# Loading one branch's weights behind, not in front of, the last gate weights

## The chip, the cores and the metric

One Trainium2 chip, all 8 cores. Every core runs the same program on its own 128 tokens and the 896 before them, with no communication between cores. The metric is device time in microseconds of the slowest core.

## What is computed

One layer of a hybrid encoder block on x (1, 1024, 1024) in float32. Cut to what matters here:

```python
h = rms_norm(x, g_pre_mix)
p_rwkv, q, k, v, z_ga, z_gb = split(h @ w_in)
y_a = rwkv7_time_mix(p_rwkv, ...)      # recurrence over the tokens, 16 heads
y_b = chunk_attention(q, k, v, rel_bias)
mixed = sigmoid(z_ga) * (y_a @ w_branch_a) + sigmoid(z_gb) * (y_b @ w_branch_b)
x = x + rms_norm(mixed @ w_out, g_post_mix)
x = x + rms_norm(memory_cross_attention(...), g_post_cross)
x = x + rms_norm(swiglu_ffn(...), g_post_ffn)
```

The change concerns three weight matrices of 1024 x 1024: the columns of `w_in` that give z_ga and z_gb (the gates), and `w_branch_b`, the output matrix of the second branch (attention).

## The kernel before

**Tiling.** A core keeps the normalised stream of its 1024-token window on chip and projects it by blocks of 128 output columns, one pair of heads after the other (8 pairs). The function `mix_phase` runs 10 iterations of 18 slots each; in each slot every engine has a hand-written list of steps. Iteration i projects pair i, does the recurrence and the attention of pair i - 1, and the last state steps of pair i - 2. Iteration 8 has no pair left to project. TensorE fills its slots with the gates instead: in slots 0 to 3 the eight units of the first gate (`ga0` to `ga7`), in slots 4 to 7 those of the second (`gb0` to `gb7`), from slot 9 to 16 the sixteen quarters of the second branch's product (`wbl`, `wbr`). Between them stand the state steps (`seq`), the attention's score and transpose steps (`sc`, `pT0`, `pT1`), transposes of the recurrence's operands (`TV`, `TB`, ...), two transposes of the memory tokens (`mT0`, `mT1`) and in slots 9 and 11 two small projections (`l1`, `l2`, line 816).

**Units.** A unit is 512 KB of weights: 256 rows by 512 columns. There are 16 gate units. Units 0 and 1 go to `w_raw`, the two buffers of the projection blocks; units 2 to 9 go to the eight slots of `ring`; units 10 to 15 go to slots 0 to 5 of `ring` again. Each gate unit is read by two float32 matmuls, recorded as four (line 781). Before the load of a unit u from 10 on, SP waits in `load_gate_unit` until unit u - 8 is used (semaphore `g_used`, or the finished product). The second branch has 8 units in a buffer of their own, `b_ring`; TensorE waits once for all eight (`b_in`) and reads them in line 787. The blocks of `l1` and `l2` go to `w_raw`, when units 0 and 1 are used.

**Order.** All these loads are issued by SP, one engine with one queue, in the order of its program: where SP waits, all that stands behind waits too. Before the block of `l1` it issues gate units 0 to 9 (0 and 1 as soon as `w_raw` is free, 2 when the last projection `av` is done), then the eight units of the second branch, then gate units 10 to 15, then the blocks of `l1` and `l2`, then one half of the table of the output gate, and, when `mT1` is done, the other half and the first eight units of the tail. The memory tokens are loaded at the start of the iteration by ScalarE's queue.

**After it.** The tail (`tail_phase`) streams 118 more units through `ring`, each split into two float32r parts by ScalarE (line 191) and the vector engine (line 199) and then multiplied (lines 209 to 211). A unit is loaded when the unit eight before it is split. `ring`, `b_ring` and the split parts lie where the normalised stream lay.

The functions that the diff touches:

Of the kernel before, what the change touches and what calls it, by code (L numbers as in the profile page):

```python
# [92 lines left out]
RAWS, SPLITS = 2, 2  # L93
# [27 lines left out]
GATE_UNITS, B_UNITS = 16, 8  # L121
# [20 lines left out]
RING, SPLIT_RING = 8, 4  # L142
# [28 lines left out]
def load_unit(e, sp, u):  # L171

    if u >= RING:
        if u - RING in WHOLE_UNITS:
            sp.wait_ge(e.u_done, u - RING + 1)
        else:
            sp.wait_ge(e.u_low, SPLIT_UNITS.index(u - RING) + 1)
    f0, f1 = FFN_UNITS
    if f0 <= u < f1:
        sp.dma_start(e.ring[:, u % RING, 0:2 * FN], e.d["ffn_units"][u - f0]).then_inc(e.u_in[u % RING], 16)  # L180
    else:
        sp.dma_start(e.ring[:, u % RING], e.d["units"][u if u < f0 else u - (f1 - f0)]).then_inc(e.u_in[u % RING], 16)
# [150 lines left out]
def skew_bias(e, eng, i):  # L333

    rows_of = bass.AP(tensor=e.ext_d.tensor, offset=2 * i * EXT + P - 1, ap=[[EXT, 2], [-1, P], [1, BAND]])
    eng.dma_start(e.bias_d[2 * i:2 * i + 2], rows_of).then_inc(e.bias_out, 16)
# [134 lines left out]
def mix_phase(e, mix):  # L471
# [96 lines left out]
    def taken_out(eng, name, i):  # L568

        for place in PLACES["yT" if name[:2] == "yT" else name]:  # L570
            eng.wait_ge(emptied[place], counts[place, name, i])

    def product_done(eng, name, i):

        place = PLACES[name][-1]
        eng.wait_ge(filled[place], counts[place, name, i])
# [10 lines left out]
    def gate_home(u):  # L587
        return u if u < RAWS else RAWS + (u - RAWS) % RING

    def gate_unit(u):  # L590

        if u < RAWS:
            return halves(raw[:, u].rearrange("p k n -> p (k n)"))
        return halves(e.ring[:, (u - RAWS) % RING])

    def gate_unit_used(eng, u):

        name, n = ("ga", u) if u < PARTS["ga"] else ("gb", u - PARTS["ga"])
        if n == PARTS[name] - 1:
            product_done(eng, name, PAIRS)  # L600
        else:
            eng.wait_ge(g_used, u + 1 - (name == "gb"))
# [14 lines left out]
    @block.sync  # L617
    def _(sp):
        sp.dma_start(mask[:], d["att_mask"]).then_inc(mask_in, 16)
        def load_gate_unit(u):  # L620
            if u < RAWS:
                product_done(sp, ("aq", "r")[u], PAIRS - 1)
            elif u == RAWS:
                product_done(sp, "av", PAIRS - 1)
            elif u >= RAWS + RING:
                gate_unit_used(sp, u - RING)
            sp.dma_start(gate_unit(u), halves(d["mix_units"][u])).then_inc(g_in[gate_home(u)], 16)

        for b in range(RAWS, BLOCKS):
            if BLOCK_ORDER[b] == ("l1", PAIRS):  # L630
                for u in range(RAWS + RING):
                    load_gate_unit(u)
                for n in range(B_UNITS):
                    sp.dma_start(e.b_ring[:, n], d["mix_units"][GATE_UNITS + 2 * (n % 4) + n // 4]).then_inc(b_in, 16)
                for u in range(RAWS + RING, GATE_UNITS):
                    load_gate_unit(u)
                for u in range(RAWS):
                    gate_unit_used(sp, u)
            before, of = BLOCK_ORDER[b - RAWS]
            if before in WHOLE_BLOCKS:  # L640
                product_done(sp, before, of)
            else:
                sp.wait_ge(w_lo, split_of(before, of) + 1)
            sp.dma_start(raw[:, b % RAWS], d["wblocks"][b]).then_inc(w_in[b % RAWS], 16)
            i = b // len(PAIR_BLOCKS)
            if b % len(PAIR_BLOCKS) == SKEW_AT and i + 1 < PAIRS:
                sp.wait_ge(e.bias_out, 16 * (i + 1))
                skew_bias(e, sp, i + 1)
        product_done(sp, "TV", PAIRS)
        sp.dma_start(gup[0][:], d["gate_up2"][:, 0]).then_inc(gup_in, 16)  # L650
        product_done(sp, "mT1", PAIRS)
        taken_out(sp, "sc", PAIRS)
        sp.dma_start(gup[1], d["gate_up2"][:, 1]).then_inc(gup_in, 16)
        for u in range(RING):

            gate_unit_used(sp, u + 10 if u + 10 < GATE_UNITS else u + RAWS)
            load_unit(e, sp, u)
        product_done(sp, "mT1", PAIRS)
        sp.dma_start(lnb[:], bass.AP(tensor=d["g_rows"].tensor, offset=ROW_LNB * D, ap=[[0, P], [1, D]])).then_inc(rows_in, 16)
        product_done(sp, "F", PAIRS)  # L660
        product_done(sp, "ownF", PAIRS)
        sp.dma_start(e.lnw, bass.AP(tensor=d["g_rows"].tensor, offset=ROW_LNW * D, ap=[[0, P], [1, D]])).then_inc(ln_in, 16)
        for u in range(RING, MIX_LOADED):
            load_unit(e, sp, u)

    @block.gpsimd
    def _(pool):
# [21 lines left out]
        for i in range(ITERATIONS):  # L689
            for slot in range(SLOTS):  # L690
                if i < PAIRS and slot == 16:
                    mask_bias(i)
                for name in steps_at(i, slot):
                    product, _, last = product_of(name)
                    if last and product in SPLIT_NAMES:
                        split_after(product, i)
# [1264 lines left out]
```

## Time and profile before

| | |
|---|---|
| median of 3 runs | 942.59 us (941.71 to 943.62) |
| profiled execution | 942.81 us |
| its longest span (core 4) | 941.0 us |
| its spans of the cores | 927.9 to 941.0 us |
| TensorE matmuls busy, core 4 | 844.2 us (90%) |
| weight loads of TensorE | 668.5 us (71%) |
| vector engine busy | 591.8 us (63%) |
| ScalarE busy | 452.2 us (48%) |
| GpSimd busy | 122.3 us (13%) |
| DMA, mean over the span | 124 GB/s |

The profile is of core 4, the slowest. Its times count from the first instruction of that core, and each other core has its own start. The time of the execution holds 1.8 us around the span. Iteration 8 runs from about 594 to 678 us; the tail follows. An "idle before" names what ended the idle time of an engine. Granted clock 1.00 is 2.4 GHz, 0.50 is 1.2 GHz.

### The profile page before, as it was taken

The page shows a single profiled execution, that of the slowest core. Times are in us where ns is not written, and L with a number is a line of the kernel's source. Part 1 is how long each engine was busy: PE and PEld are TensorE (multiplying, and loading weights), DVE is VectorE, ACT ScalarE, POOL GpSimd, SP SyncE. Part 2 cuts the span into 40 slices and gives each one's busy share as a digit, 9 for nine tenths or more (in the row PEclk, how much of TensorE's full clock was granted, in tenths as well). Part 3 has the DMA queues.
Part 4 walks back from the last instruction along what each step waited for, and adds up shares of the span by engine and source line. Part 5 has one row for each costly group of instructions (what it writes and reads, how often), then busy time and mean ns, then how long its engine had stood idle before and what let it go on. Part 6 is the DMA issues. An engine that isn't in the chain of part 4 may idle for free. (4 is left out here: it accounts for less than half of the span.)

```text
span 941.0 us, 20040 instructions; the slowest of 8 cores (927.9 to 941.0 us)
## 1 busy us (share of the span) xinstructions
PE 844.2 (90%) x8518; PEld 668.5 (71%) x8518; DVE 591.8 (63%) x1134; ACT 452.2 (48%) x664; POOL 122.3 (13%) x53
## 2 busy tenths in 40 slices
PE   1699999999999999999999999969986776699976
PEld 1478789779779779769769769525654665399965
DVE  2615786677677577577577677425384572278865
ACT  5435563463463463454454454243234363277764
POOL 0222312112212212112111111000061000000000
PEclk9899999999999999999999999989987787678878
DMA  8322312202212212112112112695444850379982
GB/s 248 115 76 83 101 49 91 90 29 88 76 44 86 75 49 83 61 54 89 58 51 91 37 51 81 210 335 154 154 121 145 271 180 16 123 236 328 327 332 91
DMA packets 37944, 117.04 MB, mean 124 GB/s; under 512 B 4032, under 2 KB 5072, under 8 KB 37856
## 3 DMA queue, kind: packets, MB, share of 16 engines
q1 hardware_dynamic: 32080, 103.69, 33.4%
q10 hardware_dynamic: 5776, 12.07, 4.2%
q8 instruction: 68, 1.11, 0.6%
q14 instruction: 20, 0.16, 0.1%
HBM read 115.17 MB, written 5.82 MB: 129 GB/s over the span
## 5 line engine op out<-in xcount | busy, mean ns | idle before, releaser
L735 PE MATMUL banks<-act_hi,w_hi 128*128 128x512 f32 (+1 forms) x528 | 204.5, 387 | 7.3 <-PEq L342 6.7
L737 PE MATMUL banks<-act_hi,w_lo 128*128 128x512 f32 (+1 forms) x528 | 187.2, 355 | 0.0
L736 PE MATMUL banks<-act_lo,w_hi 128*128 128x512 f32 (+1 forms) x528 | 186.5, 353 | 0.0
L199 DVE TENSOR_TENSOR unit_lo<-ring,unit_hi 128x704 fp32r<-128x704 f32 (+1 forms) x114 | 124.7, 1098 | 41.2 <-ACT unit_hi L191 38.9
L191 ACT ACTIVATE unit_hi<-ring 128x704 fp32r<-128x704 f32 (+1 forms) x114 | 103.5, 909 | 66.4 <-PE banks L211 52.6
L676 POOL TENSOR_TENSOR w_lo<-w_raw,w_hi 128x1024 fp32r<-128x1024 f32 x31 | 74.5, 2402 | 428.7 <-ACT w_hi L1000 428.7
L735 PEld LDWEIGHTS banks<-act_hi,w_hi 128*128 128x128 f32 x528 | 99.7, 189 | 36.5 <-issue 16.0
L737 PEld LDWEIGHTS banks<-act_hi,w_lo 128*128 128x128 f32 x528 | 99.7, 189 | 11.9
L736 PEld LDWEIGHTS banks<-act_lo,w_hi 128*128 128x128 f32 x528 | 100.0, 189 | 9.9 <-issue 1.9
L1251 DVE SCALAR_TENSOR_TENSOR state<-banks,chunk_decay,chunk_add 128x64 f32<-128x64 f32 x112 | 31.6, 282 | 83.7 <-PE banks L772 83.6
L1373 DVE TENSOR_TENSOR lane_products<-a_lanes,inverse_lanes 128x126 f32<-128x126 f32 (+22 forms) x248 | 77.6, 313 | 5.4
L1375 DVE TENSOR_TENSOR inverse_lanes<-inverse_lanes,lane_products 128x126 f32<-128x126 f32 (+22 forms) x248 | 63.7, 257 | 8.5
L209 PE MATMUL banks<-unit_hi,y_hi 128*128 128x352 f32 (+1 forms) x160 | 61.6, 385 | 6.4 <-DVE y_lo L1809 2.6
L210 PE MATMUL banks<-unit_hi,y_lo 128*128 128x352 f32 (+1 forms) x160 | 59.6, 373 | 0.0
L211 PE MATMUL banks<-unit_lo,y_hi 128*128 128x352 f32 (+1 forms) x160 | 59.4, 371 | 0.0
L772 PEld LDWEIGHTS banks<-state,chunk_map 64*64 64x64 f32 x416 | 20.6, 134 | 44.9 <-issue 43.0
L209 PEld LDWEIGHTS banks<-unit_hi,y_hi 128*128 128x128 f32 x160 | 34.9, 218 | 9.2 <-DVE y_lo L1809 2.8
L1412 DVE TENSOR_TENSOR row<-row,banks 128x1024 f32<-128x1024 f32 x8 | 9.8, 1222 | 48.8 <-PE banks L772 48.8
L1107 ACT ACTIVATE att_v<-banks 128x320 f32<-128x320 f32 x16 | 6.1, 434 | 65.9 <-PE banks L737 65.9
L816 PE MATMUL banks<-h_own,w_raw 128*128 128x129 f32 (+1 forms) x288 | 35.9, 277 | 0.8 <-DVE sig_gate L1246 0.8
L781 PE MATMUL banks<-ring,h_own 128*128 128x512 f32 x56 | 29.0, 646 | 8.4 <-DMA ring<-in_mix_units 8.2
L211 PEld LDWEIGHTS banks<-unit_lo,y_hi 128*128 128x128 f32 x160 | 35.0, 219 | 1.9
(289 smaller groups left out, 1542.0 us busy)
## 6 DMA issues: line engine op xcount, KB each, us to landing
ring<-in_units SPq DMA_DIRECT2D x54, 512.0 KB, 5.3
w_raw<-in_wblocks SPq DMA_DIRECT2D x51, 512.0 KB, 3.9
ring<-in_ffn_units SPq DMA_DIRECT2D x64, 352.0 KB, 6.3
ring<-in_mix_units SPq DMA_DIRECT2D x14, 512.0 KB, 16.4
bias_scratch<-ext_scratch SPq DMA_DIRECT2D x8, 640.0 KB
bias<-bias_scratch ACTq DMA_DIRECT2D x8, 640.0 KB, 4.0
x_tok<-in_x_win SPq DMA_DIRECT2D x8, 512.0 KB, 12.4
b_ring<-in_mix_units SPq DMA_DIRECT2D x8, 512.0 KB, 19.1
```

What stands on the lines that cost most here:

```text
L191: e.nc.scalar.activation(e.u_whi[:, k % SPLIT_RING, 0:width_of(u)], e.ring[:, u % RING, 0:width_of(u)], ACT.Copy).then_inc(e.u_high, 1)
L199: e.nc.vector.tensor_tensor(e.u_wlo[:, k % SPLIT_RING, part], e.ring[:, u % RING, part], e.u_whi[:, k % SPLIT_RING, part].bitcast(F32), AL ...
L209: e.nc.tensor.matmul(to, hi, w_high, start=kt == first, stop=False)
L210: e.nc.tensor.matmul(to, lo, w_high, start=False, stop=False)
L211: last = e.nc.tensor.matmul(to, hi, w_low, start=False, stop=kt == last_kt)
L676: tt(wlo[:, n % SPLITS], loaded(pool, *SPLIT_BLOCKS[n]), whi[:, n % SPLITS].bitcast(F32), ALU.subtract).then_inc(w_lo, 1)
L735: mm(to, whi[:, s, kt], e.hi[:, kt, cols], start=kt == 0, stop=False)
L736: mm(to, whi[:, s, kt], e.lo[:, kt, cols], start=False, stop=False)
L737: last = mm(to, wlo[:, s, kt], e.hi[:, kt, cols], start=False, stop=kt == KT - 1)
L816: last = mm(banks[0][:, tokens], w[:, kt], e.h_own[:, kt, tokens], start=kt == 0, stop=kt == KT - 1)
L1373: tt(W, each(A_lane[:, s, s + 1:], pairs), row, ALU.mult).then_inc(inv, 1)
L1375: tt(T_lane[:, s + 1:, 0:pairs], T_lane[:, s + 1:, 0:pairs], W, ALU.subtract).then_inc(inv, 1)
```

## The change

SP issues gate units 10 to 15 directly after gate units 0 to 9, and the eight units of the second branch after them. What SP waits for ahead of each load, the buffers, the semaphores and all other engines stay.

```diff
             if BLOCK_ORDER[b] == ("l1", PAIRS):
                 for u in range(RAWS + RING):
                     load_gate_unit(u)
+                for u in range(RAWS + RING, GATE_UNITS):
+                    load_gate_unit(u)
                 for n in range(B_UNITS):
                     sp.dma_start(e.b_ring[:, n], d["mix_units"][GATE_UNITS + 2 * (n % 4) + n // 4]).then_inc(b_in, 16)
-                for u in range(RAWS + RING, GATE_UNITS):
-                    load_gate_unit(u)
                 for u in range(RAWS):
                     gate_unit_used(sp, u)
```

`RAWS` is 2, `RING` 8, `GATE_UNITS` 16, `B_UNITS` 8.

## Rows read from the trace of the kernel before

**Rows 1.** Spans of the cores, with the mean granted TensorE clock.
```profile
...
core 0: 927.9 us, clock 0.942
core 1: 940.5 us, clock 0.938
core 2: 940.7 us, clock 0.933
core 3: 940.8 us, clock 0.931
core 4: 941.0 us, clock 0.938
...
```

**Rows 2.** TensorE's timeline, core 4: start, duration, instruction, [idle before, releaser].
```profile
...
599.83 3.70 PE L781 MATMUL banks<-ring,h_own 128*128 128x512 f32 x8
...
612.65 1.98 PE L781 MATMUL banks<-ring,h_own 128*128 128x512 f32 x4
...
620.70 0.76 PE L858 MATMUL banks<-consts,probs 128*128 128x128 f32 x5
629.14 3.75 PE L781 MATMUL banks<-ring,h_own 128*128 128x512 f32 x4 [7.67 <-DMA ring<-in_mix_units]
...
643.93 1.99 PE L781 MATMUL banks<-ring,h_own 128*128 128x512 f32 x4
...
651.75 1.95 PE L816 MATMUL banks<-h_own,w_raw 128*128 128x129 f32 x16
653.54 1.88 PE L787 MATMUL banks<-b_ring,att_out 128*128 128x512 f32 x4
...
```

**Rows 3.** Timelines of the vector engine and of ScalarE, core 4.
```profile
...
633.31 0.28 DVE L1251 SCALAR_TENSOR_TENSOR state<-banks,chunk_decay,chunk_add 128x64 f32<-128x64 f32 x1 [11.33 <-PE banks L772]
...
636.17 0.70 ACT L1028 ACTIVATE row<-banks 128x640 f32<-128x640 f32 x1 [11.89 <-PE banks L858]
...
```

**Rows 4.** SP's queue in the timeline, core 4: DMA issues.
```profile
...
593.16 4.85 SPq L627 DMA_DIRECT2D ring<-in_mix_units  x8
598.05 11.73 SPq L634 DMA_DIRECT2D b_ring<-in_mix_units  x8
609.83 9.35 SPq L627 DMA_DIRECT2D ring<-in_mix_units  x6
619.30 2.68 SPq L644 DMA_DIRECT2D w_raw<-in_wblocks  x2
...
```

**Rows 5.** Landings of the six gate units issued from 609.8 on, core 4.
```profile
...
DMA to landing us min/median/max: 18.1/19.2/20.0
```

**Rows 6.** Stretches of core 4: busy times, TensorE clock, DMA share, GB/s.
```profile
...
610.00:622.00 12.00, 10.71 (x49) 4.97 (x47) 5.51 (x26) 9.92 (x14) 0.00 (x0) 1.00 1.01 338
622.00:629.00 7.00, 0.00 (x0) 0.00 (x0) 0.00 (x0) 2.28 (x3) 0.00 (x0) 0.80 1.01 342
629.00:633.20 4.20, 4.06 (x9) 1.48 (x9) 0.00 (x0) 0.00 (x0) 0.00 (x0) 0.51 1.00 348
...
```

**Rows 7.** The chain's two DMA waits, and the stretch behind 654, core 4.
```profile
...
878.24 7.72 DMA ring<-in_ffn_units
...
887.73 8.47 DMA ring<-in_units
...
654.00:941.00 287.00, 234.78 (x1438) 190.03 (x1436) 175.04 (x226) 141.18 (x190) 17.33 (x7) 0.82 0.59 196
...
```

**Rows 8.** TensorE's timeline on cores 1, 2 and 3, in this order.
```profile
...
627.16 3.75 PE L781 MATMUL banks<-ring,h_own 128*128 128x512 f32 x4 [6.88 <-DMA ring<-in_mix_units]
...
627.43 3.75 PE L781 MATMUL banks<-ring,h_own 128*128 128x512 f32 x4 [6.73 <-DMA ring<-in_mix_units]
...
626.02 3.75 PE L781 MATMUL banks<-ring,h_own 128*128 128x512 f32 x4 [5.51 <-DMA ring<-in_mix_units]
...
```

**Rows 9.** First use of the second branch's units on cores 0 and 2.
```profile
...
647.63 1.88 PE L787 MATMUL banks<-b_ring,att_out 128*128 128x512 f32 x4
...
651.87 1.88 PE L787 MATMUL banks<-b_ring,att_out 128*128 128x512 f32 x4
...
```

## The prediction

> **What bounds the kernel now.** I read the spans of all cores first [rows 1]. The slowest cores end within half a microsecond of each other (940.5 to 941.0 us on cores 1 to 4), so a change must shorten all of them to shorten the kernel. The profiled execution took 942.81 us, 1.8 us more than its longest span, and lies 0.2 us above the median of the runs. Then TensorE's timeline in the stage the edit touches, the iteration that multiplies the gate units [rows 2]. TensorE has almost no gap there but one: four transposes end at 621.46, and the next matmul, on the third unit of the second gate (unit 10), starts at 629.14 after 7.67 us, released by the transfer of that unit. That first unit's four matmuls then take 3.75 us, where unit 7's took 1.98. Nothing else fills this hole: the vector engine waits 11.33 us for TensorE in it and ScalarE 11.89 [rows 3]. So in this place the end is set by one transfer, and a microsecond taken from its arrival is a microsecond of the chain.
>
> Why is it late? SP's timeline and the landings say it [rows 4, 5]. SP issues units 2 to 9 at 593.2 to 598.0, then the eight units of the second branch, which takes it 11.73 us (as I read it, a full queue takes a new one only as an old one leaves), and comes to unit 10 at 609.83. Unit 10 and the five behind it land 18.1 to 20.0 us after their issue, 19.2 in the median. Its ring slot was free long before: it needs unit 2 used, and units 2 and 3 were used in the 3.70 us from 599.83 [rows 2]. The second branch's units, in contrast, are first read at 653.54 [rows 2].
>
> **What the edit removes.** No instruction is added or removed: the same 22 transfers of 512 KB go through the same queue, eight of them now behind six others. Between 610 and 633 the transfers run at 338 to 348 GB/s with the DMA engines fully busy [rows 6]; at about 340 GB/s 512 KB take 524,288 B / 340 GB/s = 1.54 us, and eight 12.3 us. Unit 10 landed at about 629.0; without the eight in front it lands at about 616.7, if it is issued in time. It can be: unit 2 is used by about 601.7 (half of the 3.70 us block). Even with the whole 19.2 us of a full queue from there it lands at 620.9, before the 621.46 at which it is wanted.
>
> The other five, each with the latency of a full queue as the upper bound. SP may issue them when units 3 to 7 are used. The block of units 2 and 3 ends at about 603.5, and unit 7's matmuls, started at 612.65, at 614.6 [rows 2]; so unit 15 is issued at 614.7 and lands by 633.9. Before, it was used from 643.93 [rows 2]; earlier by the gain of 9.4 us worked out below, that is 634.5. So even the bound covers it by 0.6 us. Likely is a slack of some 10 us: with 1.54 us each, a latency of 19.2 us means about twelve transfers outstanding, and here there are five or six, so that unit 15 lands at about 616.7 + 5 x 1.54 = 624.4. The units between stand likewise, each issued and each wanted some 3 us after the one before.
>
> **The sum on core 4.** The wait goes: 7.67 us. The half-speed unit goes too: 3.75 - 1.98 = 1.77 us. The granted clock is 0.80 over 622 to 629 and 0.51 over 629 to 633.2, where it is 1.00 before and after [rows 6]: TensorE fell from 2.4 to 1.2 GHz after it had stood idle, and rose again when it had worked. Without the hole I let it stay at 2.4 GHz. Together 9.44 us. The Trainium skill (TensorE: Matmul & The Clock Gate, HAM oscillation) prices such a stretch at the throttled time times one half. By the granted clocks above that time is 2.8 + 4.1 = 6.9 us, the price 3.5 us, and the sum would be 11.1. The row disagrees, because TensorE stood still through the first part of the stretch; I keep 1.77.
>
> **What moves back, and its cover.** The eight units of the second branch. As the 22 transfers are the same and the queue does not run dry (SP reaches them at about 615, when units up to 15 still fill it until 624), the last of them lands when the last of the 22 landed before: issued by 619.2, plus 19.2, 638.4 [rows 4, 5]. They are wanted at 653.54 - 9.44 = 644.1. Cover 5.7 us. Upper bound: SP needs the same 11.7 us to issue them as in the full queue, is done at 626.5, and they land 19.2 us later at 645.7, which costs 1.6 us. Behind them in SP's order stand the two weight blocks of the last projections, issued from 619.30, so the first lands at 638.5; it is wanted at 651.75 - 9.44 = 642.3 [rows 2, 4]. Cover 3.8 us. Upper bound: issued at 627.0, 0.5 us behind the branch's last, landed at 646.2, costs 3.9 us. The two are not added, as TensorE needs the block first and the branch's units right behind it. I take nothing for both: with five transfers outstanding instead of twelve, SP's first issues are not held. Behind them in SP's order there are only the tables of the last gate, used at the end of the iteration. ScalarE filled part of the hole with the scaling of the memory rows; it was done with it 11.89 us ahead of its copy at 636.17, at 624.28 [rows 3]. That copy now comes at 626.7. Cover 2.4 us, cost nothing.
>
> **Does the gain reach the end?** The last stage has two DMA waits of 7.7 and 8.5 us on its chain [rows 7], in which ScalarE's split of a unit waits for its transfer. But that stream is paced by ring slots which TensorE frees, and starts when TensorE has freed them, so it starts earlier by the same time; nothing in it is tied to a fixed hour. I carry the gain on one to one.
>
> **The slowest core.** The same hole on the others [rows 8]: core 1 6.88 + 1.77, core 2 6.73 + 1.77, core 3 5.51 + 1.77. New spans: core 1 931.9, core 2 932.2, core 3 940.8 - 7.3 = 933.5, core 4 931.6. Core 3 is now last: 933.5, with 1.8 around it 935.3, less 0.2 to compare with the median: **935.1 us**, faster by 7.5. What the clocks do after 654 is the uncertain part: from the first use of the second branch's units to the end the cores take 280.3 us (core 0, from 647.63) to 288.8 (core 2, from 651.87) [rows 1, 9]. If all of them fall into a shorter pattern the time is up to 5 us less; the slowest, being the slowest of eight, can hardly be more than 3 us longer. Own range 930.5 to 938.
>
> **Rivals.** Changes within 0.2% (1.9 us) can't be told from none.
> *The wait moves to the weight block* (chance 0.10): SP is held for the full 11.73 us by the eight issues, and the first block comes 3.9 us late. Then 935.1 + 3.9 = 939.0. For: in the profile SP is held whenever it issues many. Against: held with twelve outstanding, not five.
> *The other gate units are late anyway, or the saved time is eaten by a wait ahead of 690* (0.05): the gate stage is bound by bandwidth as a whole. The 22 transfers take the whole time from 593 to 638; if the second branch's units were wanted at the pace at which they arrive, nothing would be won: 942.6. Against: the branch's units, issued by 609.8, lay ready from 629.0 on and were first read at 653.54, 24.5 us later [rows 2, 4, 5].
> *Slower* (0.05): TensorE's clock behind 654. Core 4 is granted 0.82 on the mean over 654 to 941 [rows 7]. If, without the rest at 622, the grant came out lower, each 0.01 would cost up to 287 x 0.01 / 0.82 = 3.5 us, where TensorE is the bound. It decides from a fall of 0.027, which takes back the 7.5 us and adds 1.9; a fall of 0.035 gives 935.1 + 12.3 = 947.4. Against: core 4, with the longest rest, takes 287.5 us from 653.54 to its end, and core 3's shorter rest of 5.51 us did not make it end later.
>
> *As forecast* 0.80.
>
> Faster by over 0.2% gathers the forecast and the first rival, 0.90; the second 0.05; the third 0.05. The range reaches from the short pattern, 930.5, to the weight block's case, 939.5, and leaves out the last two rivals and the edges of the first two.
>
> **What would show it.** Right: no wait of TensorE on a gate unit over 1 us between 600 and 640; unit 10 issued before 603; granted clock 1.00 through 620 to 640; the eight units issued from 615, landed by 639, no wait on them; the last weight block without a wait; every milestone from 650 on earlier by 7 to 9.5 us. Wrong: a wait of the projection of line 816 or of line 787 on its DMA; or milestones earlier at 650 that are no longer so at 830.

## The result, and the profile after

The changed kernel takes 934.27 us in the median of four runs (933.3 to 938.04), the kernel before 942.6. The ratio is 0.9919, with a 95% interval of 0.989 to 0.9948; repeated with more runs it was 0.9892 (0.9854 to 0.993), 932.29 us. The prediction was 935.1 us with a range of 930.5 to 939.5. Ratios and their intervals, here and in the table below, leave out runs in which the cores of one die ran at a lowered clock; the medians are of all runs, so a ratio is not the quotient of two medians.

The profiled execution is the slowest of the four, 938.04 us. Its spans and clocks, core by core:

```profile
...
core 0: 936.2 us, clock 0.937
core 1: 930.1 us, clock 0.936
core 2: 932.0 us, clock 0.936
core 3: 930.6 us, clock 0.936
core 4: 928.5 us, clock 0.942
core 5: 925.5 us, clock 0.949
core 6: 932.5 us, clock 0.938
core 7: 928.8 us, clock 0.938
...
```

Against [rows 1], cores 1 to 4 are 8.7 to 12.5 us shorter, and core 0, which had the shortest span before, is 8.3 us longer and has the longest. The place of the edit has to be read on a core that shows it cleanly. Core 4's TensorE timeline, the lines that answer to [rows 2]:

```profile
...
609.72 1.98 PE L781 MATMUL banks<-ring,h_own 128*128 128x512 f32 x4
...
618.14 0.77 PE L858 MATMUL banks<-consts,probs 128*128 128x128 f32 x5
618.75 1.88 PE L781 MATMUL banks<-ring,h_own 128*128 128x512 f32 x4
...
620.82 1.98 PE L781 MATMUL banks<-ring,h_own 128*128 128x512 f32 x4
...
631.56 1.98 PE L781 MATMUL banks<-ring,h_own 128*128 128x512 f32 x4
...
638.45 1.97 PE L876 MATMUL banks<-consts,bt 128*128 128x128 f32 x8 [2.06 <-DVE memory_lo L1332]
640.21 2.51 PE L816 MATMUL banks<-h_own,w_raw 128*128 128x129 f32 x16
642.56 1.88 PE L787 MATMUL banks<-b_ring,att_out 128*128 128x512 f32 x4
...
```

The transposes end at 618.75 and unit 10 follows at once, in 1.88 us; the next unit takes 1.98. The 7.67 us wait and the 3.75 us unit are gone. The last gate unit starts at 631.56, the small projection at 640.21, the branch's first product at 642.56. New is what stands ahead of the projection: the transposes behind the wait of 2.06 us take 1.97 us and the projection 2.51 us, where it took 1.95 before [rows 2].

SP's queue on core 4, answering to [rows 4]:

```profile
...
591.20 20.87 SPq L627 DMA_DIRECT2D ring<-in_mix_units  x14
612.11 4.76 SPq L636 DMA_DIRECT2D b_ring<-in_mix_units  x8
617.00 1.13 SPq L644 DMA_DIRECT2D w_raw<-in_wblocks  x2
...
```

SP now waits inside the gate units (20.87 us for fourteen, most of it until a slot is used), and gives out the branch's eight in 4.76 us instead of 11.73. The landings say why. Unit 10, unit 15 and the branch's eight, each with its time to landing:

```profile
...
L627 SPq DMA_DIRECT2D ring<-in_mix_units x1: 328/328/328, 599.9 to 599.9; - x1
...
DMA to landing us min/median/max: 11.7/11.7/11.7
```

```profile
...
L627 SPq DMA_DIRECT2D ring<-in_mix_units x1: 327/327/327, 611.7 to 611.7; - x1
...
DMA to landing us min/median/max: 7.8/7.8/7.8
```

```profile
...
L636 SPq DMA_DIRECT2D b_ring<-in_mix_units x8: 442/547/711, 612.1 to 616.3; - x8
...
DMA to landing us min/median/max: 8.9/12.4/15.8
```

Unit 10 is issued at 599.9 and lands 11.7 us later, unit 15 needs 7.8, where all six took about 19.2 [rows 5]. The queue is short because SP fills it only as slots come free. Unit 15 lands at 619.5 and is read at 631.56. The branch's last unit is issued at 616.3 and lands within 15.8 us, by 632.1, over 10 us ahead of its use.

Stretches of core 4, answering to [rows 6] and [rows 7] (columns as there; the last but two is the granted clock, then DMA share and GB/s; the last stretch ends with the span):

```profile
...
610.00:622.00 12.00, 11.00 (x48) 5.21 (x48) 6.43 (x28) 9.76 (x14) 0.00 (x0) 1.00 1.00 340
622.00:629.00 7.00, 7.00 (x59) 3.59 (x59) 4.11 (x16) 0.70 (x1) 0.00 (x0) 1.00 1.01 341
629.00:641.00 12.00, 9.70 (x56) 6.45 (x51) 6.06 (x19) 4.82 (x12) 0.00 (x0) 0.87 0.82 258
643.00:928.50 285.50, 233.21 (x1438) 188.46 (x1436) 171.76 (x226) 141.35 (x190) 17.36 (x7) 0.83 0.61 193
...
```

The DMA engines work as before, 340 GB/s, and TensorE works through 622 to 629, at a clock of 1.00 where it was 0.80. From 629 to 641 it is granted 0.87: a new stretch at 1.2 GHz. The grant is 0.99 over 636 to 638, where TensorE is busy for 0.39 of 2.00 us, and 0.50 over 638 to 640. Over the 285.5 us behind the branch's first product core 4 is granted 0.83, as good as the 0.82 before.

### The profile page after: what moved, and what is told of

The parts are those of the page before. It is cut to its first block and busy times, and to the rows that moved or that the text cites. A ratio compares the mean times of both kernels' runs of the same rounds, so it can differ in the third digit from the quotient of the medians.

```text
span 936.2 us, 20040 instructions; the slowest of 8 cores (925.5 to 936.2 us)
## 1 busy us (share of the span) xinstructions
PE 847.9 (91%) x8518; PEld 673.9 (72%) x8518; DVE 591.7 (63%) x1134; ACT 452.2 (48%) x664; POOL 122.1 (13%) x53
## 5 line engine op out<-in xcount | busy, mean ns | idle before, releaser
L210 PEld LDWEIGHTS banks<-unit_hi,y_lo 128*128 128x128 f32 x160 | 36.0, 225 | 1.4
```

Of the source, the lines that this page charges most:

```text
L210: e.nc.tensor.matmul(to, lo, w_high, start=False, stop=False)
```

## The experiments

Two lengths cut each profile at the same places on all cores: the **stage**, from the first gate matmul to the branch's first product (on core 4 before: 653.54 - 594.92 = 58.6 us, after: 642.56 - 592.96 = 49.6), and the **tail**, from there to the end of the span. Means over the eight cores of one profiled execution each; "wait" is TensorE's wait for transfers in the stage, per core. "Ratio" is time against the kernel before.

| kernel | wait us | stage us | tail us | median us | ratio (95%) |
|---|---|---|---|---|---|
| before | 5.98 | 57.4 | 285.4 | 942.6 | |
| changed | 0.30 | 50.0 | 286.7 | 934.27 | 0.9919 (0.989 to 0.9948) |
| changed, again | 0.31 | 49.3 | 283.6 | 932.29 | 0.9892 (0.9854 to 0.993) |
| branch behind unit 10 | 6.06 | 56.8 | 288.0 | 943.81 | 0.9993 (0.9958 to 1.0028) |
| branch behind unit 12 | 4.57 | 55.7 | 282.8 | 944.22 | 1.0 (0.9967 to 1.0034) |
| branch behind unit 14 | 1.70 | 50.9 | 282.5 | 939.23 | 0.9922 (0.9884 to 0.9959) |
| branch on ScalarE's queue | 4.12 | 53.8 | 282.5 | 940.51 | 0.9955 (0.9931 to 0.9979) |
| branch behind the blocks | 0.17 | 49.7 | 284.5 | 932.58 | 0.9889 (0.9855 to 0.9922) |
| projection first | 0.22 | 48.2 | 286.7 | 930.59 | 0.9868 (0.9834 to 0.9903) |
| both of these | 0.18 | 46.5 | 284.2 | 929.91 | 0.9862 (0.9825 to 0.9899) |

The four runs with the branch behind unit 10, 12, 14 and on ScalarE's queue shared a chip on which the kernel before took 946.48 us; for the last three kernels of the table and the repetition it took 942.67. So times are compared through the ratio.

**Where in the queue the eight stand.** Three kernels put the branch's units at places between the two orders:

```diff
-                for u in range(RAWS + RING, GATE_UNITS):
+                for u in range(RAWS + RING, RAWS + RING + k):
                     load_gate_unit(u)
                 for n in range(B_UNITS):
                     sp.dma_start(e.b_ring[:, n], ...).then_inc(b_in, 16)
+                for u in range(RAWS + RING + k, GATE_UNITS):
+                    load_gate_unit(u)
```

With k = 1: 

> The branch's eight units are issued behind gate unit 10, ahead of units 11 to 15. Theory A (place in the queue: a gate unit is late by 1.54 us for each transfer in front of it, and the wait moves to the first unit behind the eight): unit 10 is no longer waited for; unit 11 lands 12.3 us later than in the changed kernel, at about 630, and is wanted at 623.8 to 624.3, so TensorE waits 6 to 7 us in front of it, with a stretch at 1.2 GHz; time 941 to 943, the change's gain all but gone. Theory B (unit 10's late issue was the whole trouble, since it alone stood behind SP's 11.7 us): no such wait, time 934 to 935.

Core 4's TensorE timeline in this kernel (its line numbers are two higher):

```profile
...
618.86 0.77 PE L860 MATMUL banks<-consts,probs 128*128 128x128 f32 x5
619.47 1.88 PE L783 MATMUL banks<-ring,h_own 128*128 128x512 f32 x4
...
626.64 3.75 PE L783 MATMUL banks<-ring,h_own 128*128 128x512 f32 x4 [5.03 <-DMA ring<-in_mix_units]
...
```

Unit 10 runs at 619.47 without a wait, and the next one, unit 11, waits 5.03 us and then takes 3.75 us at half clock. On all eight cores the wait for unit 11 is 5.0 to 6.3 us. The expected range was 6 to 7, so a little less, but theory B is gone: it asked for no such wait, and the ratio is 0.9993. SP's queue there:

```profile
...
591.93 9.01 SPq L627 DMA_DIRECT2D ring<-in_mix_units  x9
600.98 7.04 SPq L636 DMA_DIRECT2D b_ring<-in_mix_units  x8
608.07 7.73 SPq L627 DMA_DIRECT2D ring<-in_mix_units  x5
...
```

The eight took SP 7.04 us, not 11.73, so SP issued unit 11 at 608.07, and it still came at 626.6. What made the unit late is the data ahead of it in the queue. The landings of units 9 and 10 show the same (issue plus time to landing): on core 4 unit 10 landed 14.7 us behind unit 9 before (614.3 and 629.0) and 1.4 us behind it in the changed kernel (610.3 and 611.6); over the eight cores it was 13.6 to 14.8 us before and 1.2 to 2.9 after. With the eight transfers in between and the DMA engines busy throughout [rows 6], a unit 10 issued earlier, but still behind the eight, could not have landed earlier.

With k = 3: 

> The branch's eight units behind gate unit 12, ahead of 13 to 15. Theory A: unit 13 lands at about 632 to 633 and is wanted at 628.5 to 629, so TensorE waits 3.5 to 4.5 us in front of it and in front of no other; time 938 to 940. Theory B: 934 to 935.

```profile
...
624.26 1.88 PE L783 MATMUL banks<-ring,h_own 128*128 128x512 f32 x4
...
631.55 3.56 PE L783 MATMUL banks<-ring,h_own 128*128 128x512 f32 x4 [5.15 <-DMA ring<-in_mix_units]
...
```

Core 4: unit 12 runs at 624.26, unit 13 waits 5.15 us and takes 3.56. Over the cores that wait is 3.1 to 5.2 us, 4.4 in the mean, where 3.5 to 4.5 was expected, and the stage is 1.7 us shorter than before. The time of 938 to 940 that was expected was missed: the ratio is 1.0 (0.9967 to 1.0034).

With k = 5: 

> The branch's eight units behind gate unit 14, ahead of unit 15 alone. Theory A: unit 15 lands at 634 to 636 and is wanted at about 634.5, so TensorE waits 0 to 1.5 us in front of it, without a stretch at half clock right behind; time 934 to 936. Theory B: 934 to 935. If the wait here is 4 us or more, the spacing of 1.54 us per transfer is wrong.

The last gate unit on core 4 and on core 1:

```profile
...
632.95 1.96 PE L783 MATMUL banks<-ring,h_own 128*128 128x512 f32 x4 [1.07 <-DMA ring<-in_mix_units]
...
```

```profile
...
634.83 3.47 PE L783 MATMUL banks<-ring,h_own 128*128 128x512 f32 x4 [2.39 <-DMA ring<-in_mix_units]
...
```

Seven cores wait 0.4 to 2.7 us for unit 15, one not at all. The two rows show the second cost. Behind 1.07 us the four matmuls take 1.96 us, behind 2.39 us they take 3.47: the short wait leaves the clock alone, the longer one does not. The expectation had a wait of at most 1.5 us and no half clock here; four cores waited 2.1 to 2.7 us and had it. Theories A and B gave this kernel the same time, so its ratio of 0.9922 decides nothing between them.

So four orders give waits of 5.98, 6.06, 4.57 and 1.70 us, and the changed one 0.30. The wait goes with the place, at the first gate unit behind the eight.

**Another queue.** The branch's units leave SP's queue and go to ScalarE's:

```diff
                     act.dma_start(mem_tok[t][:], ...).then_inc(mem_in, 16)
+                product_done(act, "av", PAIRS - 1)
+                for n in range(B_UNITS):
+                    act.dma_start(e.b_ring[:, n], ...).then_inc(b_in, 16)
```

> The branch's eight units leave SP's queue altogether: ScalarE issues them right behind the memory rows, at about 595, and SP issues the sixteen gate units without a break. Theory A as first come, first served within a queue, and both queues sharing the same DMA engines: from 596 on the gate units land at half the pace, about 3 us apart, so that now units 4 to 9 (wanted from 604.7 on) are late; waits of TensorE of 5 to 9 us in total, but ahead of 616 and not at 622; time 938 to 944. Theory C (only SP's own holding by the eight issues made unit 10 late, not the bandwidth they take): waits under 1.5 us, time 934 to 936.

Core 0's TensorE timeline, five of its eight waits (its line numbers are two lower):

```profile
...
606.76 1.96 PE L779 MATMUL banks<-ring,h_own 128*128 128x512 f32 x4 [0.44 <-DMA ring<-in_mix_units]
...
610.61 1.96 PE L779 MATMUL banks<-ring,h_own 128*128 128x512 f32 x4 [0.94 <-DMA ring<-in_mix_units]
...
613.48 1.96 PE L779 MATMUL banks<-ring,h_own 128*128 128x512 f32 x4 [0.65 <-DMA ring<-in_mix_units]
...
619.75 1.96 PE L779 MATMUL banks<-ring,h_own 128*128 128x512 f32 x4 [0.74 <-DMA ring<-in_mix_units]
...
633.08 1.96 PE L779 MATMUL banks<-ring,h_own 128*128 128x512 f32 x4 [1.43 <-DMA ring<-in_mix_units]
...
```

This is theory A's picture in kind: many short waits from 606 to 633, 5.84 us in total, since gate units now arrive some 3 us apart. The branch's units took 15.2 to 33.2 us to land on this core. Waits were 1.8 to 6.0 us over the cores, less than the 5 to 9 expected at the low end, and they did not end ahead of 616, as expected, but ran on past 622 on every core. One more thing was not expected: no gate unit ran at half clock. As much waiting, in pieces of 0.2 to 1.8 us, cost the gate units only itself. The stage is 3.6 us shorter than before, the mean wait 1.9 us. The half-clock units that are gone make 1.8 us of the difference and a stretch granted 0.81, told of below, 0.7; against it stands 1.0 us more at half clock near 645, where seven of the eight cores fell to 1.2 GHz.

The Trainium skill (DMA: Bandwidth & Descriptors, Queues, rings and completion order) says that a DMA engine takes turns between the queue rows that have work. The run agrees: on core 0 unit 9 landed at 619.6 with the branch's units on a second queue, and before at 609.4, with the eight behind it in its own queue (the stage began 2.1 us earlier there). In one queue the branch's units delay only what stands behind them; on a second queue they delayed gate units that are not behind them.

**The cover of what was moved.** The branch's units stand behind the weight blocks of `l1` and `l2` as well:

```diff
-                for n in range(B_UNITS):
-                    sp.dma_start(e.b_ring[:, n], ...).then_inc(b_in, 16)
...
+        for n in range(B_UNITS):
+            sp.dma_start(e.b_ring[:, n], ...).then_inc(b_in, 16)
         product_done(sp, "TV", PAIRS)
```

> The branch's eight units stand another two transfers back, behind the weight blocks of the last two projections. If they have cover (landed by about 637, first read at 643 or later), their landing moves to about 640 and nothing waits: the time of the changed kernel within its noise. The blocks, in turn, land 12 us earlier. If the cover were already used up, TensorE would wait up to 3 us for them in front of the branch's first product, and the time would be 2 to 3 us longer.

The branch's loads on core 4, and TensorE's first use of them:

```profile
...
L648 SPq DMA_DIRECT2D b_ring<-in_mix_units x8: 447/608/1556, 614.9 to 619.4; - x8
...
DMA to landing us min/median/max: 12.5/15.8/19.3
```

```profile
...
644.00 1.88 PE L787 MATMUL banks<-b_ring,att_out 128*128 128x512 f32 x4
...
```

The last is issued at 619.4 and lands by 638.7; it is read at 644.00. No core waits for a branch unit, and the ratio (0.9889) is that of the changed kernel beside it (0.9892). The cover was real, with some 5 us to spare even here.

**The changed kernel again.** 

> The changed kernel once more, as the measure for the runs beside it and for the size of the gain. Theory A (the wait for gate unit 10 and its half-clock unit, 7.3 to 9.4 us on the slow cores, carried to the end one to one): ratio to the kernel before 0.990 to 0.993. Rival (the profile of the slowest core shows longer tails behind the stage, so part is given back): 0.994 or more.

0.9892 is just below theory A's 0.990 to 0.993, and its interval holds all of that range and leaves out the rival's 0.994. The mean tail was 283.6 us here, 286.7 in the other profile and 285.4 before. These means show no give-back and rule none out, as in the repetition no core was granted 0.81 in its tail, and in the other two every core was, for 65 to 97 us.

**The clock near 640.** On core 0 the stage gained least. Its timeline in the changed kernel:

```profile
...
608.33 1.96 PE L781 MATMUL banks<-ring,h_own 128*128 128x512 f32 x4 [1.39 <-DMA ring<-in_mix_units]
...
641.88 1.09 PE L876 MATMUL banks<-consts,bt 128*128 128x128 f32 x8 [2.06 <-DVE memory_lo L1332]
642.81 3.44 PE L816 MATMUL banks<-h_own,w_raw 128*128 128x129 f32 x16
646.05 2.08 PE L787 MATMUL banks<-b_ring,att_out 128*128 128x512 f32 x4
...
```

Unit 5 waited 1.39 us for its transfer, and the projection behind the 2.06 us wait took 3.44 us, not 1.95. In the changed kernel five cores fell to 1.2 GHz near 640, in the repetition four, in the run above seven; before, only cores 1 and 3 did at the same instructions. It is not only the missing long wait that brings the fall: with the branch behind unit 12 five cores had both, the long wait with its half-clock unit and the fall near 645. The last two kernels let TensorE do the projection in that hole:

```diff
     if i == PAIRS:
-        found = found + PE_MEMORY.get(slot, [])
+        found = PE_MEMORY.get(slot, []) + found if slot == 9 else found + PE_MEMORY.get(slot, [])
```

> The changed kernel, and TensorE does the projection of slot 9 of the gate iteration ahead of the transposes beside it, not behind them. Behind the memory rows' transposes TensorE waits 2.06 us for the vector engine, and on five of eight cores its clock then falls to one half for 3 us, where the projection takes 2.5 to 3.4 us and not 1.95. With the projection in that hole: the wait under 0.3 us, no half-clock stretch near 640, the branch's first product 2.0 to 3.5 us earlier; time 2 to 3 us under the changed kernel. Its weight block is wanted 2 us earlier, at 636.4 to 640, where it landed at 634.6 to 639: a wait of up to 1 us on it is possible. Rival: the vector engine's inverse sets the pace a few us later (its result is ready 2.4 us ahead of use), or the block is late, and the time is that of the changed kernel.

> Both: the projection ahead of the transposes, and its weight blocks issued ahead of the branch's units. As the run before, without any wait on the block; the branch's units, landing at about 640, are wanted at 640.5 to 644, so a wait of up to 1 us may stand there instead. Time 2 to 3 us under the changed kernel, at best 931.

Core 4's TensorE timeline in the second of them:

```profile
...
637.43 1.95 PE L816 MATMUL banks<-h_own,w_raw 128*128 128x129 f32 x16
639.66 1.09 PE L876 MATMUL banks<-consts,bt 128*128 128x128 f32 x8 [0.28 <-DVE memory_lo L1332]
640.59 1.88 PE L787 MATMUL banks<-b_ring,att_out 128*128 128x512 f32 x4
...
```

The projection takes 1.95 us from 637.43, the transposes wait 0.28 us and take 1.09. In both kernels no core's clock fell to 1.2 GHz between 600 and 670, and no core waited for a block or a branch unit. The stage is 46.4 to 47.0 us on all eight cores in the second kernel, 2.8 us less than the repetition's mean, as expected. (In the first, cores 0 and 1 were granted 0.81 through the whole stage, which lengthened it to 52.8.) Medians of 930.59 and 929.91 beside 932.29 fit a gain of 2 us, but their intervals overlap, so the times alone don't settle it. The last kernel is the fastest of all that ran, with a ratio of 0.9862.

## Why the prediction was right, and where not

**The wait and its cause: right.** The hole was one late transfer, late by the eight in front, and it went. k = 1 shows that moving unit 10 alone is not enough: the wait goes to unit 11. The prediction names both SP's 11.73 us and the queue's data and takes its term, 12.3 us, from the data. That was the right one of the two: with SP held for 7.04 us only, the wait was still 5.0 to 6.3 us. One of its signs, no wait over 1 us on a gate unit, failed outside the mechanism: on core 0 TensorE waited 1.39 us for unit 5, a unit ahead of all that was moved.

**Unit 10 lands at 616.7: forecast 5.1 us too late.** It landed at 611.6 on core 4, the core of the sum. 4.1 of these are not the edit's: unit 9, ahead of the eight in both kernels, landed that much earlier too. The eight in front had cost 13.3 us on this core (14.7 less 1.4), not 12.3. On core 0 it landed at 616.2, but it had landed at 623.3 there before, not at 629.0, so that agreement with 616.7 is chance. The upper bounds with 19.2 us were never near: on these two cores units 10 to 15 took 7.8 to 14.6 us.

**The half-clock unit, 1.77 us: right in kind, wrong in the sum.** "Without the hole I let it stay at 2.4 GHz" failed on five cores of eight. On core 4 the new stretch costs (1.97 - 1.09) + (2.51 - 1.95) = 1.44 us of the 1.77. On the other side core 3 had lost more than the one unit before:

```profile
...
630.12 2.79 PE L781 MATMUL banks<-ring,h_own 128*128 128x512 f32 x4
...
650.08 3.01 PE L816 MATMUL banks<-h_own,w_raw 128*128 128x129 f32 x16
...
```

2.79 us for 1.98 on the next unit, and 3.01 for 1.95 on the projection, 1.9 us that the sum left out. Core 3's stage fell from 59.3 to 49.0 us, where 7.3 was forecast.

Over all cores the stage fell by 7.4 us (8.1 in the repetition), 5.7 of it wait. The rest, 1.7 and 2.5 us, is for the most part clock, and of three pieces: gate units at half clock had cost 1.8 us a core and cost nothing after; half clock near 640 cost 0.5 us more than before (0.3 in the repetition); and a grant of 0.81, at which a gate unit takes 2.39 us and not 1.98, had cost the gate units 0.7 before, cost 0.6 after and nothing in the repetition. Only the first two belong to the edit.

The Trainium skill (TensorE: Matmul & The Clock Gate, HAM oscillation) would price core 4's slow stretch before the change at 3.5 us. The rows show 1.77, as TensorE stood still in the first part of that stretch.

**The cover of the moved loads: right.** No wait on them anywhere. For the block 3.8 us were forecast and core 4 had 6.4, for the branch's units 5.7 and it had over 10; the least of the eight cores had 4.0 and 7.1.

**Carried to the end: right on core 4 and in the time, not on every core.** Core 4's span fell by 12.5 us, of which the stage is 9.0, the start (first gate matmul) 2.0 and the tail 1.5. The prediction's own sign of being wrong, a milestone earlier at 650 and no longer at 830, stands on two cores: the same ScalarE instruction came 1.4 us earlier at 650 and 3.9 us later at 830 on core 0, 3.7 us earlier and at the same time on core 6. On cores 1 to 4, the slow ones of the sum, 8 to 14 us were still there at 830. Core 0's tail:

```profile
...
647.63:927.90 280.27, 230.57 (x1440) 187.67 (x1438) 174.83 (x226) 141.36 (x190) 17.33 (x7) 0.83 0.61 199
...
646.05:936.20 290.15, 239.07 (x1439) 193.76 (x1438) 174.90 (x226) 141.52 (x190) 17.34 (x7) 0.81 0.59 191
...
```

The first row is the kernel before, the second the changed one. TensorE's matmuls were busy 8.5 us longer, at a granted clock of 0.81 where it was 0.83, and the busy time of the vector engine and of ScalarE moved by less than 0.2 us.

**Core 3 now the last: wrong.** It ended at 930.6 and core 0 at 936.2: its first gate matmul came 2.5 us later than before, its stage was 4.1 us shorter and its tail 9.9 us longer (290.2 for 280.3). In the three other runs of the changed kernel the longest was core 3 twice, with 932.5 and 931.5 us, and core 1 once. The metric takes the worst of eight. The stages of cores 1 to 4 fell by 9.0 to 10.4 us, where 7.3 to 9.4 was forecast, and tails of other cores took part of that back, so that 935.1 lies within 1 us of the median is partly luck. The tails' range of 280.3 to 288.8 us did not hold core 0's 290.2; the time stayed inside the range all the same.

**The rivals.** The block was not late (with the projection 2 us earlier its cover still held, by 0.3 us on core 4). The branch's units were not needed sooner. The slower case, by a lower clock in the tail, did not come on the whole: the grant over the tail, as a mean of the eight cores, was 0.825 before and 0.823 after. On core 0 it fell most, from 0.83 to 0.81, and the tail grew.

Single tails run from 277 to 293 us over the ten profiles, and in each profile the longer ones have on the whole the lower granted clock (a correlation of -0.64 to -0.94 in nine of them, -0.38 in the repetition). That is no proof of what comes first, as a core that waits more may also be granted less. Why one core is granted less than another stays open.

## What to carry to other kernels

In a queue that is full, the price of a transfer is paid by what stands behind it: count the bytes ahead of each load against the time at which it is wanted, and order loads by that time, not by when their buffers are free. Move all that is wanted sooner: moving only the first hands its wait to the next. When a long wait of TensorE goes, look at the next short one as well: the clock may fall there too, and work moved into it can take the wait away, as the projection did here.

## What was not expected of the hardware

Ahead of the gate units a wait in one piece cost more than the same wait in many. In these runs, waits of 0.2 to 1.8 us ahead of a gate unit left its four matmuls at 1.95 or 1.96 us, even with eight of them in 30 us, and waits from 2.06 us up were followed by 2.85 to 3.75 us. No wait between 1.80 and 2.06 us was seen. The same 2.06 us wait ahead of the transposes brought a stretch at 1.2 GHz on some cores and not on others, in every kernel that has it: on one core of eight with the branch behind unit 14, on seven with it behind the blocks or on ScalarE's queue.
